# A hybrid recurrent and attention block with expert retrieval on eight cores: GpSimd's elementwise work moved to VectorE and ScalarE

**Profiler page.** The page is one execution under the profiler, slowest core; times in us unless marked ns, Lnnn a source line. Parts: engine busy times, 40 slices in busy tenths (PEclk is TensorE's granted clock), DMA queues, the critical chain, the costliest instruction groups (busy, mean ns, idle before and its releaser), DMA issues.

```text
span 403.8 us, 3633 instructions; the slowest of 8 cores (395.9 to 403.8 us)
## 1 busy us (share of the span) xinstructions
PE 262.8 (65%) x1240; PEld 123.2 (31%) x1240; DVE 246.0 (61%) x499; ACT 88.8 (22%) x143; POOL 180.7 (45%) x154
## 2 busy tenths in 40 slices
PE   5899987799998669995816363460722615409086
PEld 1475553463662135675602020110100101002031
DVE  0973999999999942273579925849046073270640
ACT  2803231166495621041141100110000000000000
POOL 2631170404312200006567675758656566574870
PEclk9599999989999858887665757575685975957669
DMA  6999999965959999816999999999999999999994
GB/s 142 341 329 338 348 316 326 340 227 164 287 161 303 332 333 338 260 64 155 311 325 317 305 314 322 323 330 312 299 330 309 330 307 314 342 304 332 284 339 181
DMA packets 32859, 117.45 MB, mean 291 GB/s; under 512 B 3652, under 2 KB 3908, under 8 KB 32584
## 3 DMA queue, kind: packets, MB, share of 16 engines
q0 software_dynamic: 18432, 67.12, 51.1%
q1 hardware_dynamic: 14408, 50.10, 38.5%
HBM read 116.94 MB, written 0.26 MB: 290 GB/s over the span
## 4 chain that ended last, share of the span: by engine, by line
DMA 25%; PE 24%; DVE 23%; issue 20%; POOL 6%; ACT 2%; SPq 0%; POOLq 0%; DVEq 0%; ACTq 0%
PE bank L1277 5%; DMA ring<-v_emb,expert 5%; PE bank L1216 5%; DVE xc L709 4%; DMA rows_early<-v_emb,expert 4%; DMA ring<-u_emb,expert 4%; DMA x_wide<-late_halves 4%; PE bank L1320 3%; POOL rows_in L457 2%; DMA rows_in<-v_emb,expert 2%; DVE rows_in L999 2%; DMA rows_early<-u_emb,expert 2%; DMA rows_in<-u_emb,expert 2%; DMA ib<-x_t 2%; POOL ring L457 2%
## 5 line engine op out<-in xcount | busy, mean ns | idle before, releaser
L1320 PE MATMUL bank<-ring,w_sel 128*64 128x512 f32 x100 | 32.3, 784 | 40.6 <-DMA ring<-v_emb,expert 30.7
L999 DVE CUSTOM_DVE_ANT_0 ring<-ring,x_wide 128x1024 f32<-128x1024 f32 x26 | 31.8, 1225 | 41.7 <-DMA ring<-u_emb,expert 41.0
L408 POOL TENSOR_TENSOR w_lo<-ring,w_hi 128x1024 fp32r<-128x1024 f32 x8 | 21.7, 2715 | 70.0 <-ACT w_hi L474 66.1
L457 POOL DMA_INDIRECT rows_in<-u_emb,expert x21 | 22.0, 1047 | 59.0 <-DVE expert L976 49.0
L1320 PE MATMUL bank<-rows_in,w_sel 128*64 128x512 f32 x76 | 24.0, 761 | 26.0 <-DVE w_sel L1013 22.2
L1320 PE MATMUL bank<-rows_early,w_sel 128*64 128x512 f32 x64 | 19.7, 748 | 29.3 <-DVE w_sel L1013 27.3
L999 DVE CUSTOM_DVE_ANT_0 rows_in<-rows_in,x_wide 128x1024 f32<-128x1024 f32 x21 | 25.2, 1223 | 19.1 <-DMA rows_in<-u_emb,expert 18.9
L596 ACT ACTIVATE acts<-dots 128x8 f32<-128x8 f32 x8 | 1.7, 209 | 155.0 <-DVEq L1002 132.1
L457 POOL DMA_INDIRECT ring<-u_emb,expert x26 | 26.5, 1021 | 16.4 <-issue 5.9
L457 POOL DMA_INDIRECT ring<-v_emb,expert x25 | 28.8, 1151 | 11.0 <-issue 8.9
L1104 PE MATMUL bank<-ring,xg_near 128*64 128x512 f32 x128 | 29.2, 598 | 1.6 <-DVE kv L740 1.6
(11 more groups left out here) (241 smaller groups left out, 501.1 us busy)
## 6 DMA issues: line engine op xcount, KB each, us to landing
ring<-slabs SPq DMA_DIRECT2D x74, 512.0 KB, 17.4
rows_early<-slabs SPq DMA_DIRECT2D x8, 512.0 KB, 9.6
ib<-x_t SPq DMA_DIRECT2D x8, 256.0 KB, 8.6
row<-rows SPq DMA_DIRECT2D x1, 1344.0 KB, 22.7
keys<-sub_keys SPq DMA_DIRECT2D x1, 1024.0 KB, 17.0
gw<-gates_w SPq DMA_DIRECT2D x1, 512.0 KB, 17.9
rows_wide<-slabs SPq DMA_DIRECT2D x1, 512.0 KB, 5.9
after_lower<-slabs SPq DMA_DIRECT2D x1, 512.0 KB, 6.8
```

Of the source, the lines that this page charges most:

```text
L408: pool.tensor_tensor(w_lo[:, m % 2, :], place(("lru", m)), w_hi[:, m % 2, :].bitcast(F32), ALU.subtract).then_inc(w_lo_ready, 1)
L457: pool.indirect_dma_start(rows_of(i), None, (u_emb, v_emb)[table], bass.IndirectOffsetOnAxis(expert[:, r, GROUPS * h2 + g:GROUPS * h2 + g ...
L999: v.tensor_tensor_reduce(slot, slot, x_wide[:], 1.0, 0.0, ALU.mult, ALU.add, dots[:, batch % 2, g:g + 1]).then_inc(dot_done, 1)
L1320: last = mm(bank[OUT_BANK][OWN * h:OWN * (h + 1), :], w_sel[:, batch % 2, g, :], rows_of(i)[:, HALF * h:HALF * (h + 1)], start=(batch == 0 ...
```

**Old kernel.**

| | us |
|---|---|
| median of 3 runs | 405.89 (405.25 to 406.4) |
| the profiled execution, its own time | 405.57 |
| its span on the slowest core (core 6) | 403.8 |
| spans of the other cores | 395.9 to 403.2 |
| busy: TensorE / VectorE / ScalarE / GpSimd | 262.8 / 246.0 / 88.8 / 180.7 |

**Task.**

```python
xn = rmsnorm(h, norm_mix_g)
lru_x, lru_g, q, k, v, g_lru, g_attn = split(xn @ w_in + b_in)
# recurrent branch, over all tokens before
xc = conv_b + sum(conv_w[k] * shifted(lru_x, k) for k in range(4))
r = sigmoid(xc @ w_rg + b_rg); i = sigmoid(xc @ w_ig + b_ig)      # 16 blocks of 64
a = exp(8 * r * log_sigmoid(lru_L)); mult = sqrt(1 - a * a)
y = scan(a, mult * (i * xc)) * gelu(lru_g)                        # h[t] = a*h[t-1] + u[t]
# attention branch: 16 query heads, 4 key heads, a window of two chunks of 64 tokens
h = h + (sigmoid(g_lru) * (y @ w_o_lru) + sigmoid(g_attn) * (attention @ w_o_attn)) @ w_out
# expert retrieval: 8 heads, top 16 of 128 x 128 products of keys
hn = rmsnorm(h, norm_ffn_g); q = hn @ w_q + b_q
best, expert = top16(scores(q, sub_keys)); gates = softmax(best)
h = h + sum(gates * gelu(hn . u[expert]) * v[expert])
```

**Modification.** GpSimd keeps only the gathers. VectorE gets the eight low halves of the weights (`lower`), the eight gate products and the two products with the root of tiles 4 and 5. ScalarE gets the squares 0 to 3. ScalarE's `upper(2)` is put ahead of the root for `inv_rms`, and `upper(3)` ahead of tile 0's sigmoids (`upper(2)` and `upper(3)` stood one step later each). The gate product of tile m stands behind `conv(m + 1)`. `lower(3)` stands behind `conv(0)`, `lower(4)`, `lower(5)` and `lower(7)` behind `conv(2)`, `conv(3)` and `conv(5)`, `lower(6)` behind `softmax_shift`. The diff, without the lines on semaphores' names:

```diff
         @block.gpsimd
         def _(pool):
-            lower(0)
-            for k in range(KB // 2):
-                pool.wait_ge(x_loaded[k], 16)
-                pool.tensor_tensor(square_of(k), ib[:, k, :], ib[:, k, :], ALU.mult).then_inc(sq_pool, 1)
-            lower(1)
-            lower(2)
-            for m in range(KB):
-                if m < 5:
-                    lower(m + 3)
-                pool.wait_ge(gate_sig, m + 1)
-                pool.tensor_tensor(ib[:, m, :], ib[:, m, :], xc[:, m % PLACES, :], ALU.mult).then_inc(gated, 1)
-            for m in POOL_ROOTED:
-                pool.wait_ge(root_ready, m + 1)
-                pool.tensor_tensor(ib[:, m, :], ib[:, m, :], xc[:, m % PLACES, :], ALU.mult).then_inc(rooted, 1)
...
@@ scalar
-            for k in range(KB // 2, KB):
+            for k in range(KB):
                 a(square_of(k), ib[:, k, :], ACT.Square).then_inc(sq_act, 1)
+            upper(2)
             act.wait_ge(ms_ready, 1)
...
-            upper(2)
+            upper(3)
             for m in range(KB):
...
                 gate_sigmoids(m)
-                if m < 3:
+                if m in (1, 2):
                     upper(m + 3)
@@ vector
+            def lower(m):
+                dve.wait_ge(*upper_ready(m))
+                v.tensor_tensor(w_lo[:, m % 2, :], place(("lru", m)),
+                                w_hi[:, m % 2, :].bitcast(F32), ALU.subtract).then_inc(w_lo_ready, 1)
+            def gate_product(m):
+                dve.wait_ge(gate_sig, m + 1)
+                v.tensor_tensor(ib[:, m, :], ib[:, m, :], xc[:, m % PLACES, :], ALU.mult).then_inc(gated, 1)
+            lower(0)
             for k in range(KB):
                 dve.wait_ge(x_hi_ready, k + 1)
...
             v.tensor_copy(w_hi[:, 1, :], place(("lru", 1))).then_inc(second_hi_ready, 1)
+            lower(1)
...
             ins.then_inc(ss_ready, 1)
+            lower(2)
             dve.wait_ge(sum_ready, 1)
...
-                if m in POOL_ROOTED:
-                    dve.wait_ge(rooted, POOL_ROOTED.index(m) + 1)
-                else:
-                    dve.wait_ge(root_ready, m + 1)
-                    chain(v.tensor_tensor(ib[:, m, :], ib[:, m, :], xc[:, m % PLACES, :], ALU.mult))
+                dve.wait_ge(root_ready, m + 1)
+                chain(v.tensor_tensor(ib[:, m, :], ib[:, m, :], xc[:, m % PLACES, :], ALU.mult))
...
                 conv(m)
                 if m == 0:
+                    lower(3)
+                if m:
+                    gate_product(m - 1)
+                if m in (2, 3, 5):
+                    lower(m + 2)
+                if m == 0:
                     decay_rates(1)
...
                 if m == 4:
                     add_bias("lru_g", lru_g[:], of_own)
                     softmax_shift()
+                    lower(6)
                     square(0)
...
             for n in range(3, 6):
                 square(n)
+            gate_product(7)
             add_bias("g_attn", sg_attn[:], of_own)
```

More of the change, by code:

```diff
@@ L82 @@
     ((0, 5), (3, 4)), (6, 7), 2, 3, 4, (1, 2))
-POOL_ROOTED = (4, 5)
 RING = 17
@@ L283, in build @@
         consts_ready = sem("consts_ready")
-        sq_pool, sq_act, ss_ready, sum_ready, ms_ready, rms_ready, inv_ready, spread_rms, inv_rms_ready = (
-            sem("sq_pool"), sem("sq_act"), sem("ss_ready"), sem("sum_ready"), sem("ms_ready"), sem("rms_ready"),
+        sq_act, ss_ready, sum_ready, ms_ready, rms_ready, inv_ready, spread_rms, inv_rms_ready = (
+            sem("sq_act"), sem("ss_ready"), sem("sum_ready"), sem("ms_ready"), sem("rms_ready"),
             sem("inv_ready"), sem("spread_rms"), sem("inv_rms_ready"))
-        near_ready, rooted = sem("near_ready"), sem("rooted")
+        near_ready = sem("near_ready")
         conv_ready, gate_mm, gate_sig, gated = (
@@ L679, in _ @@
             total = rb[:, PLACES - 1, :]
-            dve.wait_ge(sq_pool, 2)
+            dve.wait_ge(sq_act, 2)
             chain(v.tensor_tensor(total, square_of(0), square_of(1), ALU.add))
             for k in range(2, KB):
-                dve.wait_ge(*((sq_pool, k + 1) if k < KB // 2 else (sq_act, k + 1 - KB // 2)))
+                dve.wait_ge(sq_act, k + 1)
                 ins = v.tensor_tensor(total, total, square_of(k), ALU.add)
```

**Predicted.** VectorE bounds up to the heads, then TensorE through tile 7, then the DMA stream to the small load. 5.88 - 9.36 + 0.80 = -2.7 us takes 405.57 to 402.9, or 403.2 us on the median's footing; range 400.9 to 406.0.

**After the run.** Change in run time: -1.0%.

The kernel after takes **0.9897** of the time of the kernel before (95% interval 0.9855 to 0.9939): 1.0% or 4.2 us less, between 2.5 and 5.9, where the forecast was 2.7 less. Its profiled execution took 405.13 us. Only three of the 20 runs of the kernel after (399.75, 402.44 and 405.13 us) enter this ratio, since the other 17 fell into a slower state that shows with either kernel, so the medians of all runs, 407.9 after and 406.4 before, don't show the gain, and whether the change makes that state more frequent stays open.

What follows compares the result with a forecast made beforehand.

Steps and rivals of the forecast that it cites:

- Relief, 9.36 us: VectorE from 44.06 to the heads: standstill beside GpSimd's work goes, -9.36 us (bounds 0 and -14.43).
- Prices: VectorE up to the heads: three `lower` at 1.24 and three gate products at 0.72 add 5.88 us.
- The new wait, +0.80: VectorE behind `conv(0)`: `lower(3)` waits for slab lru 3 and `upper(3)`, starting at 44.86 instead of 44.06.
- rival D: More gain: slab lands 1.6 us earlier, or no lower TensorE clock at 82.8 (1.7 us); 401.5, both 399.9; chance 0.12.
- The start costs nothing: Ahead of `conv(0)`: `lower(1)`, `lower(2)` and four squares may delay it 2.7 us for nothing, covered by the slab's landing.
- TensorE dense for 34.4 us behind the heads: Heads to end of tile 7: TensorE's list stays 34.4 us, so tile 7 ends 2.7 us earlier.
- `lower(6)` at zero: VectorE behind `softmax_shift`: about 2 us standing for `upper(6)` costs nothing; if wrong, probabilities' transposes 1 to 2 us late.
- The small load moves with tile 7: DMA stream behind tile 7: the small load stands in line and so comes 2.7 us earlier, near 142.3.
- rival E: DMA stream behind tile 7 doesn't move, small load stays at 145, no change; chance 0.13 together with Rival A.
- Rival A: Idle ahead of tile 3 lowers TensorE's clock and takes the gain: 404.8 to 405.9; chance 0.13 together with rival E.
- 3.8 us free: TensorE up to the heads: 6.5 us free now, 3.8 after the shift, to absorb a lower clock.
- Rival C: GpSimd isn't what holds VectorE: nothing relieved, +6.7, 412.6 us; chance 0.10 shared with two other slower cases.

Runs made afterwards that it cites:

- e5: Kernel after with all eight low halves of the weights back on GpSimd; ratio to the kernel before 0.9865 (0.9816 to 0.9915).
- e6: Kernel after with the gate products back on GpSimd; no interval for the ratio, runs took 397.68 to 408.55 us.
- e10: Kernel after with the squares of the first four input tiles back on GpSimd; ratio to the kernel before 0.9932 (0.9884 to 0.9981).
- e7: Kernel after with lower(3) behind conv(1) instead of conv(0); ratio to the kernel before 0.9749 (0.9687 to 0.9811).
- e11: Kernel after with slab lru 3 loaded two slabs earlier, behind q 3; ratio to the kernel before 0.9747 (0.9711 to 0.9783), median 393.84 us.
- e12: e11 with lower(6) behind the first square instead of ahead of it; ratio to the kernel before 0.9762 (0.9722 to 0.9801).
- e3: Kernel after with 14 unread matmuls on TensorE ahead of the gates of tile 1; no interval for the ratio, runs took 403.79 to 418.05 us.
- e4: Kernel after with 20 unread subtractions added on GpSimd, nine of them up to the heads; ratio to the kernel before 1.0308 (1.0207 to 1.041).

**Why the forecast held, and which steps missed.**

- **Relief, 9.36 us**: right. e5 and e6 put the two kinds of GpSimd work back: 6.5 + 2.7 = 9.2 us. In e6 a step of 0.17 on `lam` takes 1.13 and ends at 47.34, GpSimd's product at 47.32; small steps wait as large ones do. The Trainium skill, SBUF — State Buffer, section "SBUF: two separate sides", has a VectorE operation with two SBUF inputs or in a two-port mode and a GpSimd operation exclude each other, the first to start holding the shared port pair for its whole length; the ends in e6 agree with that. This step reads one tensor, and no run here shows the mode that it ran in.
- **Prices**: right. `lower` 1.22, product 0.68.
- **The new wait, +0.80**: right in place, missed in size. I took slab 3's landing, 43.69, from core 6; on the other cores of that trace it landed at 41.5 to 43.5. In the kernel after `lower(3)` starts at 42.4 to 42.9 on cores 1 to 4, 44.06 on core 5 and 45.48 on core 0, not 44.86. It is also 42.62 on core 6, where the slab is now issued at 20.77, not 23.49: the late issue was that execution's, and cores 0 and 5 have it in this one (23.50 and 22.35). From `lower(3)` to the heads I had 33.84 us; core 3 took 33.98. In the medians the first step on `lam` stood at 43.2 before and `lower(3)` stands at 42.9 after: this term measured -0.3, not +0.80. With the other two terms as forecast that gives -3.8 at the heads, and -3.9 (80.4 to 76.5) was measured. That is the first half of rival D.
- **The start costs nothing**: right as to the end (e10), but it moves by -3.2 us, where I had allowed for up to 2.7 later. GpSimd's squares had also held VectorE's `x_lo` (core 1: eight in 10.10 us before, 0.75 each alone after), and its low half 1 the adds (four in 4.95 us, 2.87 after). e10 shows 2.3 of the 3.2. That they would count without the wait for slab 3 is argued: no run moves the start with that wait gone. The forecast named the wait and not what it was worth: VectorE stands 4.7 us on core 3, and e7 and e11 get 6 us back for it.
- **TensorE dense for 34.4 us behind the heads**: missed by 1.7. It is 32.69 now. The lower level of the earlier trace rows at 82.8 doesn't come, since TensorE no longer waits ahead of the heads (0.3 us at most on cores 0 to 5). That is D's second half. In e5, where TensorE waits 1.21 and 2.20 us ahead of k's and q's transposes (core 0), the stretch takes 34.2 again.
- **`lower(6)` at zero**: right, VectorE stands 2.22 us there, and e12, where it stands 0.66, is no faster.
- **The small load moves with tile 7** (against rival E): right. It is used 28.2 us behind tile 7 before, 28.6 after and 27.8 in e11, while tile 7 itself moved by 10 us.
- **Rival A**: its idle time came (3.81 us) and its lower level too, but it costs at most 0.5 us (e3), as there is room: TensorE had 6.5 us free up to the heads, and 3.81 of idle time and 39.34 - 37.11 = 2.2 of longer matmuls now fill 6.0 of it. My "3.8 us free" was wrong here. I had not taken off the new idle time itself, so a slightly longer stretch would have cost in full.
- **Rival C**: out. e4 shows the contention without any of GpSimd's results being used. The Trainium skill, Perfetto Trace Analysis, section "Optimizing Scalar/DVE Operations", says that offloading a saturated VectorE, even to GpSimd, may make sense, and that between those two it might not help. For the low halves the second is what e5 shows: off VectorE they take 6.5 us of its time, on it 3.7. But e5 shows where it helps: a wait that would stand in VectorE's queue stands in GpSimd's.

In sum: heads 3.9 us and tile 7 5.3 us earlier in the medians, beside 4.2 us (2.5 to 5.9) of the whole time. The forecast's 2.7 is inside the interval, near its lower end. The relief and the prices were right; the two missed steps, the new wait (1.1 us) and the dense stretch (1.7 us), both had the same sign and both were named as rival D. Of the 5.3 us at tile 7, 1.1 is not seen in the whole time; that difference lies within the interval (2.5 to 5.9), and no run here explains it.

**What to carry to other kernels.**

Count what a second engine costs the bound one by the over-long instructions beside it, and compare that with the work itself: 6.5 against 3.7 us here for three low halves. When work moves onto a bound engine, look first at what each moved instruction waits for, since its wait comes along: here one wait took 6 of the some 9 us that the change could have given at the heads (80.4 before, 71.5 and 71.8 without the wait), and moving one line or one slab gave it back. And take a landing time from all cores, not from the slowest one: its late issue can be that execution's alone.

**What the runs showed of the hardware.**

- A stand of VectorE beside GpSimd lasts to GpSimd's end whatever VectorE's own length: 128x8 elements took 1.13 in place of 0.17 us (e6), and 1.25 (e4).
- GpSimd's own instructions vary too: the products of e6 take 1.27 to 1.82 us on core 0, the low halves of e5 2.35 to 3.32. That fits a stand of GpSimd beside VectorE, which no run here takes apart.
- Two waits of TensorE of 1.21 and 2.20 us, close together, came ahead of a stretch at the lower level (e5, core 0, 0.83 from 70 to 80 us; 34.2 us in place of 32.8), while one of 0.93 us (e11) did not. Over the cores: two such waits (the second 2.2 us) were followed by 34.1 us or more from heads to tile 7 on 8 of 8 cores in e5 and 6 of 8 before; one wait of 1.9 us by 34.4 on 3 of 4 cores in e10 and 3 of 7 in e3, the rest took 32.7 to 32.8; waits up to 1.0 us on none of 8 (e11). A longer wait makes the lower level likely here and does not force it.
